# Index scores in pairs of heads: two 64-row matmuls side by side instead of two zero-padded 128-row ones

### Which function is being tuned?

```python
def index_scores(qi, wi, ki, q_pos, k_pos):
    dots = jnp.einsum("bthd,bld->bthl", qi.astype(jnp.float32), ki.astype(jnp.float32))
    s = jnp.einsum("bth,bthl->btl", wi.astype(jnp.float32), jax.nn.relu(dots))
    return jnp.where(k_pos[None, None, :] <= q_pos[None, :, None], s, -jnp.inf)
...
        sc = index_scores(qib, wib, ki, tb, k_pos)
        _, idx = lax.top_k(sc, topk)
        valid = idx <= tb[None, :, None]
        return sparse_attend(qb, take_rows(k, idx), take_rows(v, idx), valid)
```

### What does the change do?

The two heads of a pair are issued one right behind the other. Each takes only its own 64 rows of the index queries and of the key copy that holds the keys in these rows. The sum over heads for the head two ahead of the pair's first follows behind both; the other sum stays where it was, at the odd step. Banks, semaphores' counts, ScalarE's and VectorE's work and the interleaving list are unchanged.

```diff
                     if k == 16 * chunk_base[p]:
                         pe.wait_ge(s_dg, p + 1)
-                    if k >= 3:
-                        pe.wait_ge(s_rl, k - 2)
-                    pe.matmul(ps[(0, 1, 7)[k % 3]][:, 0:ncol], lhsT=QIT[:, h // 2, TORD[p] * 128:(TORD[p] + 1) * 128],
-                              rhs=KIT[:, h % 2, k0:k0 + ncol], start=True, stop=True).then_inc(s_qk, 1)
-                    if h >= 2:
+
+                    if h % 2 == 0:
+                        for r in range(2):
+                            if k + r >= 3:
+                                pe.wait_ge(s_rl, k + r - 2)
+                            pe.matmul(ps[(0, 1, 7)[(k + r) % 3]][:, 0:ncol],
+                                      lhsT=QIT[64 * r:64 * r + 64, h // 2, TORD[p] * 128:(TORD[p] + 1) * 128],
+                                      rhs=KIT[64 * r:64 * r + 64, r, k0:k0 + ncol], start=True, stop=True).then_inc(s_qk, 1)
+                        if h >= 2:
+                            head_sum(k - 2)
+                    elif h >= 2:
                         head_sum(k - 2)
```

### Where does the old version spend its time?

How to read it: one execution, slowest core, us unless ns; L and a number is a source line. 1 busy time by engine, 2 the same in 40 slices (tenths; PEclk the granted TensorE clock), 3 DMA queues, 4 the chain that set the end, 5 groups by cost and what they waited for, 6 DMA issues and landing times.

```text
span 1140.8 us, 20962 instructions; the slowest of 8 cores (1119.5 to 1140.8 us)
## 1 busy us (share of the span) xinstructions
PE 999.9 (88%) x6395; PEld 491.1 (43%) x6395; DVE 568.8 (50%) x1452; ACT 537.4 (47%) x1153; POOL 200.4 (18%) x386
## 2 busy tenths in 40 slices
PE   0586899999999699999999967888889898588999
PEld 0353554444455254455565522333334443133443
DVE  0575756622133457533233317886888788711211
ACT  2475755422333000144554247889988987410000
POOL 1053452100000000012221053020202211220000
PEclk9998999999999799999999989999999999889999
DMA  9759429840142724389999016000000000168443
GB/s 207 223 170 209 124 55 157 140 74 1 23 73 37 111 57 74 54 142 165 163 162 159 11 29 121 1 1 1 1 2 1 1 2 1 38 109 220 133 131 111
DMA packets 26508, 99.65 MB, mean 87 GB/s; under 512 B 4856, under 2 KB 6912, under 8 KB 20512
## 3 DMA queue, kind: packets, MB, share of 16 engines
q0 software_dynamic: 9792, 59.05, 31.7%
q1 hardware_dynamic: 16608, 39.25, 11.1%
HBM read 146.53 MB, written 10.81 MB: 138 GB/s over the span
## 4 chain that ended last, share of the span: by engine, by line
PE 68%; DVE 12%; DMA 8%; issue 5%; ACT 5%; POOL 1%; DVEq 1%; SPq 0%; ACTq 0%; POOLq 0%
PE ps L783 24%; PE ps L746 11%; PE ps L1009 9%; PE ps L931 5%; DVE t L1392 5%; DMA t<-xall 4%; PE ps L956 4%; PE ps L723 3%; DMA t<-ptab 2%; PE ps L943 2%; ACT t L1612 1%; PE ps L944 1%; PE ps L981 1%; DVE t L1022 1%; PE ps L983 1%
## 5 line engine op out<-in xcount | busy, mean ns | idle before, releaser
L783 PE MATMUL ps<-t,t 128*128 128x512 bf16 (+1 forms) x1920 | 308.4, 314 | 10.5 <-DMA t<-w_f 10.5
L783 PEld LDWEIGHTS ps<-t,t 128*128 128x128 bf16 x1920 | 139.2, 98 | 154.9 <-issue 17.8
L1612 ACT ACTIVATE t<-ps 128x512 bf16<-128x512 f32 (+1 forms) x320 | 159.8, 556 | 17.5 <-PE ps L956 12.9
L1392 DVE TENSOR_SCALAR_CACHE_REDUCE t<-t,t 128x512 bf16<-128x512 f32 (+7 forms) x112 | 158.2, 1413 | 14.5 <-DVE t L1397 0.7
L931 PE MATMUL ps<-t,t 128*128 128x512 bf16 (+1 forms) x320 | 115.0, 369 | 20.7 <-ACT t L1612 18.5
L1009 PE MATMUL ps<-t,t 128*128 128x512 bf16 (+1 forms) x576 | 126.6, 382 | 4.1 <-DVE t L1421 4.1
L746 PE MATMUL ps<-t,t 128*128 128x512 bf16 x576 | 130.0, 379 | 0.0
L956 PE MATMUL ps<-t,t 128*128 128x512 bf16 (+1 forms) x320 | 113.4, 373 | 7.7 <-POOL t L660 7.7
L1628 ACT ACTIVATE t<-ps 128x512 bf16<-128x512 f32 x144 | 85.9, 597 | 32.8 <-PE ps L983 27.8
L1009 PEld LDWEIGHTS ps<-t,t 128*128 128x128 bf16 (+1 forms) x576 | 55.2, 97 | 75.3 <-issue 9.5
L1421 DVE TENSOR_TENSOR t<-ps,t 128x512 f32<-128x512 f32 (+1 forms) x36 | 24.8, 690 | 114.7 <-PE ps L1009 95.8
(11 more groups left out here) (195 smaller groups left out, 1252.1 us busy)
## 6 DMA issues: line engine op xcount, KB each, us to landing
t<-w_f POOLq DMA_DIRECT2D x20, 1024.0 KB, 13.4
t<-xall SPq DMA_DIRECT2D x17, 1024.0 KB, 6.1
t<-w_q POOLq DMA_DIRECT2D x4, 2048.0 KB, 19.7
t<-w_out POOLq DMA_DIRECT2D x4, 2048.0 KB, 23.7
t<-xall SPq DMA_DIRECT2D x32, 256.0 KB
y_own<-t SPq DMA_DIRECT2D x32, 256.0 KB
t<-w_kv POOLq DMA_DIRECT2D x4, 592.0 KB, 22.5
t<-norm_in SPq DMA_DIRECT2D x1, 1024.0 KB, 13.3
```

The lines of the kernel that those rows point to most:

```text
L783: ins = pe.matmul(ps[bk][:, 0:nn], lhsT=Wf[l % NF][:, kt, sub * 128:(sub + 1) * 128], rhs=xnT_own[:, kt, c0:c0 + nn], start=kt == 0, stop= ...
L1392: chain(v.tensor_scalar(out=junk[:, 0:nk], in0=X, scalar1=bis[:, 6:7], scalar2=None, op0=ALU.is_ge, op1=ALU.add, accum_out=bis[:, 7:8]))
L1612: ac.activation(out=Rh[k % 6][:, 0:ncol], in_=ps[(0, 1, 7)[k % 3]][:, 0:ncol], func=AF.Relu).then_inc(s_rl, 1)
```

### What were the times without the change?

| | before |
|---|---|
| time, median of 3 runs | 1141.97 us (1140.18 to 1143.7) |
| the profiled execution | 1142.38 us |
| its span, slowest core (others) | 1140.8 us (1119.5 to 1140.8) |
| TensorE busy, share of span | 999.9 us, 88% |
| VectorE busy | 568.8 us, 50% |
| ScalarE busy | 537.4 us, 47% |
| score matmuls L956, 320 | 113.4 us busy, 373 ns each |
| sums over heads L931, 320 | 115.0 us busy, 369 ns each |
| relu L1612, 320 | 159.8 us busy, 556 ns each |
| share of the chain that ended last: TensorE, VectorE, ScalarE | 68%, 12%, 5% |

### Did it help?

Run time went up by 0.69%.

| | before | after |
|---|---|---|
| time, median of 6 runs each | 1142.84 us (1139.53 to 1148.12) | 1151.33 us (1148.34 to 1152.76) |
| the profiled execution, span of its slowest core | 1142.38 us, 1140.8 us | 1151.85 us, 1150.3 us |
| attention stage, first relu to last slot scores, mean of the cores | 331.4 us | 338.5 us |
| score matmuls, busy | 113.4 us | 76.6 us |

The changed kernel is slower by 0.69% (ratio 1.0069, 95% interval 1.0039 to 1.0098), 7.9 us. The stage accounts for 7.1 us of it (one profiled execution each); from the last slot to the end the cores take 130 to 138 us in both. One execution each of two kernels further down, 1266.1 and 1275.54 us, in which the cores of one die ran over a tenth longer at a lower granted clock, is left out of their times.

A forecast was written before the change was run, and what follows sets the result against it. TensorE and ScalarE were taken to share the limit in the middle of the attention stage. Switches of 42 us less 27 us of overlap gave TensorE 15 us more, a third (5 us) on the searches' path: 1146 us, range 1131 to 1168.

The forecast's parts named there:

- The switch: Attention stage, TensorE: each change between 128 and 64 rows costs 0.12 to 0.14 us, 42 us over 160 pairs.
- The overlap: Score matmuls: two half-row matmuls side by side save 0.217 us less a stagger of about 0.03, some 27 us in all.
- the split by a late relu: Score pairs: when the relu is late, the wait for the second bank splits the pair and nothing runs side by side.
- 15 us more for TensorE: Attention stage: switches of 42 us less 27 us saved by overlap leave TensorE 15 us more.
- a third on the path: Of TensorE's 15 us more, waits for relu absorb most; a third, 5 us, falls on the path of VectorE's searches.
- TensorE's waits for relus: From 720 to 910 us TensorE waits 15.5 us for ScalarE's relu, said to absorb most of the added work.
- The other side: Weight loads pulled ahead, switches vanish: TensorE sheds 27 us, ScalarE lets about two thirds through, 1131 us; chance of faster 0.27.

### Why the kernel became slower, as forecast, and where the sum was off

**The main cause: each pair makes TensorE go from 128 rows to 64 and back, which costs more than running the two scores side by side returns.** With the pairs' order but the old 128-row operands the kernel took 1140.5 us, 0.9986 of the kernel before; with two changes of row count per pair and no overlap 1153.86 us, 1.0125; with the changes of row count and the overlap, which is the change, 1151.33 us, 1.0069. The attention stage takes 329.2, 343.4 and 338.5 us in these three (mean of the cores; 331.4 before). So the row counts cost about 1.4% (14.2 us of the stage) and the overlap returns about 0.6% (4.9 us); the order costs nothing that can be measured. A part of these differences is clock, told below.

**The switch: the mechanism was right, its size too large.** The prediction put a switch at 0.12 to 0.14 us, 42 us over 160 pairs: it took the whole time that two groups of eight small matmuls need beyond their columns. Start by start, the same trace has less: from the last transpose of such a group to the first 64-row matmul 0.152 us, where transposes follow each other at 0.056, and from the last 64-row matmul to the next full one 0.123 us, where 64-row matmuls follow each other at 0.029. That is 0.094 to 0.096 more. In the changed kernel a 64-row matmul starts 0.311 us after the 128-row one ahead of it, where 128-row matmuls follow each other at 0.215, and a sum starts 0.305 us after a 64-row matmul: 0.09 to 0.10 each. Summed over the stage of core 3, against the order alone, the starts into the pairs take 14.8 us more and the starts out of them 14.0: 28.8 us. The Trainium skill's page "TensorEngine Tiling (Array Packing)", section "Tiling Modes", says that a change of the tiling mode drains TensorE. The trace agrees that a change costs; whether the last matmul is finished first it can't show, as the next starts 0.31 us after one that lasts 0.38 by the profile, but whose end is modelled.

**The overlap: real, but not for every pair.** The prediction named the split by a late relu, but gave every pair a gain all the same: 27 us (26.4 by its own terms), with 0.03 us between the two starts of a pair. In the traces the two scores of some 100 of 160 pairs start within 20 ns of each other, most of them 3 to 4 ns apart, and 42 to 47 pairs are split by more than 0.2 us, as the second score waits until the relu has emptied its bank (three banks serve the scores). On the same core the intervals within pairs sum to 37.0 us, to 57.0 with 128 rows in the same order: 20.0 us returned. The Trainium skill's page "TensorE: Matmul & The Clock Gate", Part 3, section "Measured speedup vs the span model", gives about 4 ns for each further tile beside the first. The unsplit pairs agree, with 3 to 4 ns.

**What of it reaches the end: too little was forecast.** The prediction had 15 us more for TensorE, a third on the path. The sums above give 28.8 - 20.0 = 8.8 us against the order alone, and the stage is 7.0 us longer than with the order alone on that core, 9.2 us on the mean of the cores (7.1 us longer than before): most of it arrives, the clock's share below included. The prediction took TensorE's waits for relus (15.5 us) for slack. Little of the new gaps fell into them: over the middle of the stage they shrank only from 14.4 to 13.9 us, while ScalarE's waits for slot scores went from 4.8 us in 14 waits to 11.5 in 35. The gaps come where TensorE is the one that is waited for. That the forecast of 1146 us lay near the measured 1151.33 is luck in part: two errors, a work too large and a share too small, that nearly cancelled.

**The clock takes a share.** In the middle of the stage, from the first mask to the sixth tile's scores (core 5), the mean granted clock was 0.96 before, 0.99 with the order alone and 0.95 with the change; its two levels are 1.00 (2.4 GHz) and 0.50 (1.2 GHz). Two cores of the kernel before that differ in little else give a price: 195.9 us with 15.2 us at the half level, 193.4 us with 8.7, about 0.4 us per us. By that price, an estimate, about 1.2 of the 4.2 us that this stretch grew over the kernel before are clock, and 5.2 of the 8.6 us that it is longer than with the order alone. The other 3.4 us of these 8.6 remain at equal clock, so the change loses by itself. Over all cores of all executions that count here the mean granted clock was 0.969 before, 0.971 with the order alone and 0.967 with the change. In the changed kernel the clock stood at 0.52 from 803.1 to 806.5 us on core 3, right behind a wait of 2.03 us; in the kernel before it stayed at 1.00 behind an equal wait at the same place in the work. Why it fell in one and not in the other stays open.

**The other side.** The prediction's strongest way to a gain was that the switches vanish, as the next weight load is pulled ahead. They didn't: the profile of the changed kernel (core 3) shows the load of the next shape at the very start of its matmul (a load at 754.06 us, its matmul at 754.07), while between matmuls of one shape it stands a full interval ahead (a load at 753.54, its matmul at 753.75).

```profile
753.54 0.10 PEld L944 LDWEIGHTS ps<-t,t 128*128 128x128 bf16 x1
754.06 0.10 PEld L959 LDWEIGHTS ps<-t,t 64*128 64x128 bf16 x2 [0.42 <-issue]
```

### What carries over to other kernels?

Half-height matmuls do run side by side, but count the changes of row count, not the matmuls: at about 0.1 us a change, a pair of 512-column matmuls that saves 0.21 us has paid nearly all of it back after two changes, and a pair split by a wait pays for its changes and gains nothing. Such a pair should pay where several follow each other without a full-height matmul between them and all their banks are free. No run here tests that; the trace of the changed kernel shows only that a 512-column pair which stands right behind another starts 0.22 us behind it, without the gap of a change (11 of the 160 pairs on core 3, at full clock); these pairs were split by over 1 us themselves, as a bank was not free. A lower busy time of an engine is no gain by itself: here the matmul busy time fell by 37 us and the kernel became slower, which only the intervals between starts and the waits of the engine behind it show.

### What did the runs show of the hardware that was not expected?

With 64-row scores in the old order, a change of row count on both sides of nearly every score matmul, TensorE fell to the half clock for whole stretches: 0.50 from 700 to 740 us, and 100 us of the stage on core 3 against 42 before, at 1212.2 us in all. No other run changes row count so often, but no run tells whether the changes themselves, the idle gaps or the half-height matmuls lowered the clock.
